# Placing the weight ring, the split weights and the arena at multiples of 1024 bytes

**Profile.** One profiled execution on the slowest core, in us unless ns is written; L12 is line 12 of the kernel. 1 busy time (PEld: TensorE's weight loads), 2 busy tenths in 40 slices (PEclk: granted clock), 3 DMA queues, 4 the chain that ended last, 5 costly groups with the idle time before them and its releaser, 6 DMA issues.

```text
span 1880.4 us, 46612 instructions
## 1 busy us (share of the span) xinstructions
PE 1814.7 (97%) x18074; PEld 1734.8 (92%) x18074; DVE 1282.0 (68%) x2615; ACT 1037.5 (55%) x2048; POOL 25.6 (1%) x20
## 2 busy tenths in 40 slices
PE   7999999999999999999999999999989988899998
PEld 7999999999999999988899999999987877799998
DVE  6788687678686665586566664666567786657754
ACT  7656656656655554555456554555455744355553
POOL 0110000110000000000000000000000000000000
PEclk9999999999999999999999999999999999999999
DMA  7455566445564555533135555565552320036553
GB/s 252 145 168 179 161 194 181 141 148 162 160 191 136 178 174 173 167 104 95 63 104 165 170 177 176 161 178 169 177 193 90 107 75 4 4 113 190 181 187 123
DMA packets 75966, 278.08 MB, mean 148 GB/s; under 512 B 8497, under 2 KB 9905, under 8 KB 75313
## 3 DMA queue, kind: packets, MB, share of 16 engines
q1 hardware_dynamic: 75824, 276.05, 47.6%
HBM read 274.96 MB, written 1.05 MB: 147 GB/s over the span
## 4 chain that ended last, share of the span: by engine, by line
PE 82%; DVE 10%; ACT 4%; issue 2%; DMA 1%; SPq 0%; DVEq 0%; ACTq 0%
PE psum L414 23%; PE psum L416 23%; PE psum L415 22%; DVE weights_low L379 3%; ACT weights_high L371 2%; PE psum L2932 1%; DMA weight_ring<-weights_in 1%; PE psum L2564 1%; PE psum L1139 1%; PE psum L725 1%; PE psum L2909 1%; PE psum L746 1%; PE psum L554 1%; PE psum L2926 1%; DVE normed L1549 1%
## 5 line engine op out<-in xcount | busy, mean ns | idle before, releaser
L379 DVE TENSOR_TENSOR weights_low<-weight_ring,weights_high 128x512 fp32r<-128x512 f32 x984 | 664.7, 694 | 442.3 <-ACT weights_high L371 431.3
L371 ACT ACTIVATE weights_high<-weight_ring 128x512 fp32r<-128x512 f32 x984 | 607.5, 628 | 539.3 <-PE psum L416 537.9
L414 PE MATMUL psum<-ffn_normed_high,weights_high 128*128 128x272 f32 (+1 forms) x1408 | 406.2, 289 | 4.0 <-DVE weights_low L379 2.6
L416 PE MATMUL psum<-ffn_normed_high,weights_low 128*128 128x272 f32 (+1 forms) x1408 | 404.5, 287 | 0.0
L415 PE MATMUL psum<-ffn_normed_low,weights_high 128*128 128x272 f32 (+1 forms) x1408 | 403.1, 286 | 0.0
L414 PE MATMUL psum<-first_normed_high,weights_high 128*128 128x256 f32 x1024 | 295.6, 289 | 2.9 <-DVE weights_low L379 2.1
L415 PE MATMUL psum<-first_normed_low,weights_high 128*128 128x256 f32 x1024 | 284.5, 278 | 0.0
L416 PE MATMUL psum<-first_normed_high,weights_low 128*128 128x256 f32 x1024 | 284.5, 278 | 0.0
L414 PEld LDWEIGHTS psum<-ffn_normed_high,weights_high 128*128 128x128 f32 x1408 | 265.2, 188 | 7.1 <-issue 6.9
L415 PEld LDWEIGHTS psum<-ffn_normed_low,weights_high 128*128 128x128 f32 x1408 | 265.1, 188 | 0.1
L416 PEld LDWEIGHTS psum<-ffn_normed_high,weights_low 128*128 128x128 f32 x1408 | 265.3, 188 | 0.0
(11 more groups left out here) (467 smaller groups left out, 3114.4 us busy)
## 6 DMA issues: line engine op xcount, KB each, us to landing
weight_ring<-weights_in SPq DMA_DIRECT2D x507, 512.0 KB, 3.6
arena<-first_in SPq DMA_DIRECT2D x1, 2176.0 KB, 10.1
consts<-const_in SPq DMA_DIRECT2D x1, 1895.0 KB, 7.5
arena<-vec_in SPq DMA_DIRECT2D x1, 1536.0 KB, 10.2
arena<-vec_in SPq DMA_DIRECT2D x1, 1152.0 KB, 5.7
residual<-x_in SPq DMA_DIRECT2D x2, 544.0 KB, 4.8
out<-normed SPq DMA_DIRECT2D x4, 256.0 KB, 2.4
weight_ring<-weights_in SPq DMA_DIRECT2D x2, 256.0 KB, 5.0
```

Of the source, the lines that this page charges most:

```text
L371: nc.scalar.activation(WH[:, n % SPLIT, half], W[:, n % RING, half], ACT.Copy).then_inc(weights_high, 1)
L379: nc.vector.tensor_tensor(WL[:, n % SPLIT, half], W[:, n % RING, half], WH[:, n % SPLIT, half].bitcast(F32), ALU.subtract).then_inc(weight ...
L414: nc.tensor.matmul(psum, WH[:, s, cols], high, start=start, stop=False)
L416: return nc.tensor.matmul(psum, WL[:, s, cols], high, start=False, stop=stop)
```

**Starting point.**

- time, median of 3 runs (lowest, highest): 1885.46 us (1885.03, 1889.59)
- the profiled execution's span: 1880.4 us
- TensorE matmuls busy: 1814.7 us, 97%
- VectorE busy: 1282.0 us, 68%
- ScalarE busy: 1037.5 us, 55%
- weights and other loads, share of the 16 DMA engines: 47.6%, 147 GB/s read over the span
- chain that ended last: TensorE 82%, VectorE 10%, ScalarE 4%, issue 2%, DMA 1%
- of it, the three products of weight tiles (lines 414, 415, 416): 23%, 22%, 23%

**Reference program.**

```python
def hybrid_layer(x, ...):
    h = rmsnorm(x, norm_g)
    proj = jnp.einsum('bsd,dc->bsc', h, w_in)          # 1024 x 8704
    ...                                                # three branches ya, yb, yc
    pb = jnp.einsum('nbsc,ncd->nbsd', ys, w_branch)
    gates = jax.nn.sigmoid(gl.reshape(B, S, N_BRANCH, D))
    merged = jnp.einsum('bsnd,nbsd->bsd', gates, pb)
    return x + jnp.einsum('bsd,de->bse', merged, w_out)

def swiglu_ffn(h, w_in, w_out):                        # D_FF = 2816
    gate, up = jnp.split(h @ w_in, 2, axis=-1)
    return (jax.nn.silu(gate) * up) @ w_out

def second_block(x, meta, ...):
    h = jnp.concatenate([jnp.broadcast_to(meta[None], (B_, N_META, D_MODEL)).astype(x.dtype), x], axis=1)
    for layer in range(DEPTH):
        h = h + 0.5 * swiglu_ffn(rms_norm(h, ffn_norm[layer, 0]), ffn_w_in[layer, 0], ffn_w_out[layer, 0])
        ...                                            # layer 0: attention and delta rule; layer 1: a recurrence
        h = h + 0.5 * swiglu_ffn(rms_norm(h, ffn_norm[layer, 1]), ffn_w_in[layer, 1], ffn_w_out[layer, 1])
    return rms_norm(h, final_norm)[:, N_META:]
```

**Change tried.** Ahead of `weight_ring` and ahead of `arena` a filler tensor is allocated that brings the next start to a multiple of 1024 bytes. Counted from the first tensor, the ring moves from byte 18,752 to 19,456 of each partition, the split weights, the residual and the small tensors move with it by the same 704 bytes, and the arena moves from 81,152 to 81,920. Every offset within a tensor stays.

```diff
+        def align(name, to):
+
+            at = (nc.sbuf_base + 31) // 32 * 32
+            if at % to:
+                sb(name, [P, (to - at % to) // 4])
+
         C = sb("consts", [P, CONST_W])
         V = sb("vectors", [P, VEC_W])
+        align("before_weights", 1024)
         W = sb("weight_ring", [P, RING, D])
         WH, WL = sb("weights_high", [P, SPLIT, D], F32R), sb("weights_low", [P, SPLIT, D], F32R)
         X = sb("residual", [P, KC, S2])
...
         SM = sb("small", [P, 64])
+        align("before_arena", 1024)
         AR_BYTE = nc.sbuf_base
         AR = sb("arena", [P, ARENA])
```

**Estimate beforehand.** The prediction took TensorE to bound the kernel and summed 0 us (streamed side), 0 us (stationary side) and -0.5 us (splits) to 1885.0 us, in 1873 to 1894; chances 0.19 faster, 0.64 same, 0.17 slower.

**After the run.** New time over old: 1.0096, so slower.

The changed kernel takes 1904.82 us (median of 4 runs, 1902.22 to 1906.46) against 1886.02 us of the kernel before in the same rounds: a ratio of 1.0096, with a 95% interval of 1.0083 to 1.0109. It is slower by about 19 us, outside the predicted range.

What follows compares the result with a forecast made beforehand.

Steps and rivals of the forecast that it cites:

- The streamed side does not care where it starts: In the weight matmuls' intervals, even and odd chunks go equally fast, so a new arena start should give 0 us.
- The stationary side: Weight tiles always start at one residue of 512 bytes; taken as 0 us, with some chance of a gain.
- The strongest way to slower: New addresses make stationary reads or neighbouring writes collide; every weight matmul loses 1 ns, 12 us in all, for 1897 us.
- What bounds the kernel: TensorE, busy 1814.7 of 1880.4 us; a gain needs shorter weight-matmul intervals or its 65.7 us of idle time.
- The splits and the transfers: Splits 5% faster would save TensorE 0.5 us over 13 waits for VectorE; quicker landing of weight transfers is hidden.

**Why the prediction was wrong.**

The main cause: the change brought the start of the weight tiles and the start of the operand that streams past them to the same place within 512 bytes. In the second layer's branch products of the first model, TensorE's interval between products rose from 113.3 to 120.0 ns. Of the first model's weight products there are 4,224 (three for each of 1024 + 192 + 192 weight tiles), and the end of that model came 18.7 us later, 4.4 ns a product on average. The average is below 6.7 because part of these products were slower before as well (117.8 ns from 317.80 to 326.28 us, for one). The time rose from 1886.02 to 1904.82 us. Moving only the arena by 64 bytes, so that the starts coincide without any multiple of 1024, gave 1900.95 us and 120.0 ns; keeping the change and moving the split weights by 64 bytes (with the residual and the small tensors behind them) gave 1886.76 us and 113.3 ns in these branch products.

- **"The streamed side does not care where it starts", so 0 us for a new arena: this step failed.** It was read from a stretch with 272 columns, the end of the mixer's output product (the prediction calls it feed-forward), whose chunks are 1,088 bytes long and in which even and odd chunks took 0.37 or 0.38 us alike. Rows of 0.01 us hide what is there: averaged over some 40 passes through the eight chunks of the feed-forward part that follows, the three products of a chunk take 375.1, 381.5, 374.3 and 382.5 ns, twice over, and after the change 381.7, 374.2, 382.5 and 375.0 ns (product starts in the timeline, without the chunks in which TensorE waited). That is the same pattern one chunk, 64 bytes, earlier, which is what a price of the distance gives. Every placement on the 64-byte grid has the same set of distances there, in another order, so their sum does not change: 960 products between two feed-forward tiles took 122.48 us before and 122.47 after. In the first model the chunks are 1,024 bytes, so one distance holds for every product, and nothing averages out.
- **The stationary side was put at 0 us because no row compared its start with another: failed in the same way.** The two starts were priced one at a time. Moving the weights alone to a multiple of 1024, with the arena following at its old distance, cost nothing (1884.44 against 1885.84 us); moving the arena alone to one cost about half of the loss (1894.82 us); it is the distance between them that has the price.
- **The strongest way to slower named the right thing and mis-sized it.** It had stationary reads collide and every weight product lose 1 ns, 12 us over 12,192 products. Measured: 6.7 ns in the branch products, about 4.4 ns over the 4,224 products of the first model, and next to nothing in the rest (from the first feed-forward product to the end, 1292.7 us before and 1294.0 after). A cost that falls on a third of the products was spread thinly over all, and the range, which ended at 1894 us, left out even the 1897 us that this sum gave.
- **What bounds the kernel: right.** TensorE's busy time went from 1814.7 to 1836.2 us and its idle time stayed at 65.7 and 64.2 us, so a few nanoseconds on a product went straight into the time.
- **The splits and the transfers: right.** VectorE's split took 694 ns before and after, ScalarE's 628 and 629, and TensorE's waits for the split were 10.6 and 9.1 us.

What is not shown is which part of the memory or of TensorE the two reads share. That it is TensorE's own two reads is argued by elimination: the 120 ns also stand in a stretch where VectorE, ScalarE, GpSimd and the DMA engines were all idle, and moving the split weights by 64 bytes, with ring and arena left in place, took away the loss. The residual and the small tensors moved with them, but no weight product of the first model reads those. How far the distance counts is open too: a distance of 512 bytes cost as much as none (1902.18 us), and the feed-forward pattern above repeats every four chunks, which is 256 bytes, but no run put the first model's operands 256 bytes apart.

**What to carry to other kernels.**

Round addresses are not neutral: before tensors are aligned, compare the start of the stationary tile with the start of the operand that streams against it, and avoid making them equal within 512 bytes (and, by the pattern of the feed-forward part, within 256, which no run tried for the first model). Where all chunks of an operand have one length that divides by 512, a single distance holds for the whole product stream, and a filler of 64 bytes decided about 0.9% of this kernel's time; where the length steps through the distances, placement averages out. Look at the interval between starts, stage by stage, and not at a sum over stages of different strides.

**What the runs showed of the hardware that was not expected.**

- Interval of one product of 256 float32 columns with a 128 x 128 weight tile, at a granted clock of 1.00, in the second layer's branches: 113.3, 117.8, 118.7 and 120.0 ns at distances of 64, 192, 384 and 0 bytes between the two starts. At 64 and at 192 both 113.3 and 117.8 ns occur. The Trainium skill, "TensorE: Matmul & The Clock Gate", section "Back-to-back issue gap", has 256 / 2.4 + 2.5 = 109.2 ns for one isolated gap; no distance tried here reached that. Less its first term, 106.7 ns, the surplus here is 16 cycles of 2.4 GHz at best and 32 at worst, an estimate.
- Out of chunks of 1,088 bytes the three products of a chunk took 374 to 382 ns by the chunk's place, repeating every four chunks, and a shift of the arena against the weights by 64 bytes (the change) moved that pattern by one chunk, by 192 bytes (arena alone, 1899.13 us) by three, and by 384 bytes (arena alone, 1894.82 us) by two, which is six less one round of four.
- The distance is not the whole state. With the weights moved by 320 bytes and the distance kept at 64, the first layer's branch products ran slower than the second layer's:

```profile
239.97 0.28 PE L421 MATMUL psum<-branches_high,weights_high 128*128 128x256 f32 x1
...
242.80 0.28 PE L421 MATMUL psum<-branches_high,weights_high 128*128 128x256 f32 x1
```

These 24 products took 2.83 us, 117.9 ns each, against 113.3 in the second layer of the same run. The kernel with the split weights moved by 64 bytes does the same (240.14 to 242.97 us), the kernel before does not there (239.63 to 242.35 us, 113.3 ns), but does from 317.80 to 326.28 us (72 products, 117.8 ns). What picks the level stays open.
